# Hybrid encoder trunk: mirrored key rows made by ScalarE and VectorE, and gate transposes placed behind the logits

## Chip, cores and metric

One NeuronCore of a Trainium2 chip runs the whole program. The metric is the device time of one execution in microseconds (us). The kernel takes about 2.9 ms.

## The reference

Two layers (DEPTH = 2) over 1024 tokens of width 1024, all in float32. Each layer normalises x, projects it, runs four token mixers of width 256, gates and merges them, and adds the result to x:

```python
proj = rms_norm(x, norm_g[l]) @ w_in[l]
y_a = dense_attention(...)      # A: latent attention, 4 heads, 1024 x 1024 logits each
y_b = dense_attention(...)      # B: grouped-query attention, 4 query heads on 2 key heads
for gi, (w, r) in enumerate(((128, 1), (512, 4), (2048, 16))):   # C: dilated windows
    o, lse = dilated_group(cq5[:, :, gi], ck5[:, :, gi], cv5[:, :, gi], r, w // (2 * r), dil_bias[gi])
alpha = softmax(lses over the three groups); y_c = sum(alpha * outs)
y_d, _ = banded_attention(...)  # D: windows of +-128 tokens, with a sink per head
y = concatenate([y_a, y_b, y_c, y_d]) * silu(gate_path)
branch = einsum("bsnc,ncd->bsnd", y, w_branch[l])
x = x + sum(sigmoid(merge_logits) * branch, over n) @ w_out[l]
```

A final RMS norm follows the second layer.

## The kernel before

The program is written engine by engine: TensorE, ScalarE, VectorE, GpSimd and the DMA queue of SyncE each have one instruction stream for a layer, in a loop over the two layers, and semaphores tie them together. An engine works strictly in the order written, so an instruction that waits holds up all that stand behind it. There is no scheduler; the order of work is written out by hand.

**Split products.** Projections are float32 products in three terms: each operand is split in a high part and a rest (`wh`, `wl` for weights, `xh`, `xl` for activations), and each tile takes high times high, high times rest and rest times high. One "fill" is the projection of 128 channels for 512 tokens: 24 matmuls (`FILL_MMS`) into one PSUM bank. GpSimd splits each weight tile (lines 2051 and 2053) into one of two buffers.

**Stacks.** For branches B, C and D logits need fewer matmuls because the query stands stacked on 128 partitions: 64 rows of its high part and 64 rows of its rest. The key then has to stand on both halves of the partitions, as a high part (`high`) and a rest (`rest`). A fill of 128 channels holds two heads, one on either half. For a key fill, ScalarE copies the high part of each head to its own 64 rows (`empty_fill`, line 1384), VectorE subtracts to get the rest in its own rows (`stack_rests`, line 1725), and GpSimd later copies high and rest to the other 64 rows (`keys_twice`, line 2072). For a query fill, ScalarE puts the high part in its own rows and VectorE the rest directly in the other rows (line 1722). `STRIDES` = (1, 4, 8): where a group has a stride, the copies write with that stride.

**Branch C.** Six passes of 16 units (a unit is one head of one block of 128 queries): groups of stride 1, 4, 8, two passes each, numbered 0 to 5. While TensorE works on pass k, it spreads the six fills of pass k + 1 over the 16 steps, 10 matmuls a step (`fills_part`, `PART` = 10): first two of keys, then two of queries, then two of values. Behind the first pass they go to two banks in turn (`fill_bank` is 2 + i % 2), and a fill waits until the one before it in its bank is emptied (`wait_fill`): `stack_rest` for keys and queries. `emptied_in(j)` gives the step in which the other engines empty fill j: 3, 5, 8, 10, 12 and 15. A step of TensorE at unit s is: logits(s), value product of unit s - 3 (line 1023), transposes of unit s - 2's probabilities (line 1008), its share of fills (line 892). VectorE at step s: maxima(s) (line 1656), copy of the transposed probabilities of unit s - 2 out of PSUM (line 1852), then `stack_rests` if a fill is due. ScalarE at step s: exponentials (line 1346), the output of unit s - 3 (line 1353), then `empty_fill` if one is due. Logits of unit s wait for the maxima of unit s - 2.

**After branch C** its three groups are combined on VectorE in two halves of four token tiles each (lines 1884 to 1905), with loads from DRAM ahead of each, and the first two fills of branch D (keys) are emptied between the halves. TensorE then transposes the combined rows and VectorE gates them (line 1682).

**Branches A and B** (`dense_attention`) run 32 units each in steps: logits(s) (lines 998, 1000), on odd s the folding of a finished pair (line 1059), transposes of the two halves of the probabilities (line 1039; part 1 of unit s - 2, part 0 of unit s - 1), on even s the product of a pair of units with the values (line 1071). VectorE takes maxima (line 1650), outputs (1671, 1675) and the rests of the probabilities (1814). Six steps after the last unit of a token tile (two tiles at once in A), the tile's output is transposed (`y_transposes`, line 1091) and VectorE multiplies it into the gate path (`gated`, line 1682). All transposes go to banks 4 and 5 in turn, and each waits for the one two before it to be read (`wait_tbank`).

Of the kernel before, what the change touches and what calls it, by code (L numbers as in the profile page):

```python
# [37 lines left out]
HD = 64  # L38
# [102 lines left out]
def build(nc, x, norm_g, w_in, q_norm_g, kv_norm_g, w_q_up, w_kv_up, gqa_q_g, gqa_k_g, win_sink,  # L141
          t5_table, w_branch, w_out, final_g, c_onehot, c_mask, c_rope_a, c_rope_b, c_ident,
          out):
    with ExitStack() as ctx:
# [693 lines left out]
        def _(pe):  # L838
# [8 lines left out]
            with pe.Fori(0, DEPTH) as l:  # L847
# [70 lines left out]
                def wait_operands(p):  # L918

                    if "g" not in p:  # L920
                        pe.wait_ge(t_freed_act, tgroups[p["v_groups"][-1][0]][1])
                    pe.wait_ge(*fill_freed_at[p["fill"] + (3 if "g" in p else 5)])
                    pe.wait_ge(stack_twice, 4 * fill_copy[p["fill"] + 1][2])
                    if p is branches[2]["passes"][0]:
                        pe.wait_ge(*fill_freed_at[p["fill"] + 5])
# [117 lines left out]
                def dense_attention(b):  # L1043
                    u0, u1 = b["span"]
                    y = iter(b["y"])
                    for s, begun, paired, tiles_of in dense_steps(b):
                        for st in tiles_of(s - 6):
                            pe.wait_ge(o_freed_dve, units[s - 6]["o_count"])
                            y_transposes(next(y), yn[:, st % 2, :])
                        if begun(s):  # L1050
# [3 lines left out]
                        if paired(s - 4):  # L1054

                            pair = (s - 4) // 2
                            pe.wait_ge(pair_emptied, pair + 1)
                            for e, v in enumerate(pair_units(pair)):
                                inc(pe.matmul(units[v]["o"], pair_out[:, pair % 2, e * P:(e + 1) * P],
                                              fold[:, :], start=True, stop=True), pv_done)  # L1060
                        if begun(s - 2):
                            transposes_part(s - 2, 1)
# [234 lines left out]
        def _(act):  # L1297
# [7 lines left out]
            with act.Fori(0, DEPTH) as l:  # L1305
# [64 lines left out]
                def empty_fill(p, j, n):  # L1370
# [10 lines left out]
                    for e in range(2):  # L1381
                        own = slice(e * HD, (e + 1) * HD)
                        high = stack_at(p, kind, j, e)[0]
                        inc(act.activation(place(high[own, :]), seen(bank[own, :]), ACT.Copy,
                                           scale=-SCALE if kind == "q" else 1.0), stack_high)

                def empty_values(p, v, n):
# [197 lines left out]
        def _(dve):  # L1585
# [10 lines left out]
            with dve.Fori(0, DEPTH) as l:  # L1596
# [110 lines left out]
                def stack_rests(p, f):  # L1707
# [3 lines left out]
                    if kind == "v":  # L1711
                        return
                    _, count, _ = fill_copy[f]
                    place, seen = fill_tokens(p, half)
                    bank = ps[:, fill_bank[f], :]
                    base = STACKS_B + 2 * (count - 1)
                    for e in range(2):
                        own, other = slice(e * HD, (e + 1) * HD), slice((1 - e) * HD, (2 - e) * HD)
                        high, rest = stack_at(p, kind, j, e)
                        dve.wait_ge(stack_high, base + e + 1)  # L1720
                        if kind == "q":
                            ins = dve.scalar_tensor_tensor(place(rest[other, :]), seen(bank[own, :]), -SCALE,
                                                           place(high[own, :].bitcast(F32)), ALU.mult, ALU.subtract)
                            continue
                        ins = dve.tensor_tensor(place(rest[own, :]), seen(bank[own, :]),
                                                place(high[own, :].bitcast(F32)), ALU.subtract)
                    inc(ins, stack_rest)
# [17 lines left out]
                for b in branches:  # L1745
# [72 lines left out]
                    for s, begun, paired, tiles_of in dense_steps(b) if n < 2 else []:  # L1818
                        for st in tiles_of(s - 6):
                            gated(next(y), st)  # L1820
                        if begun(s):
                            maxima(s, u0)
                        if paired(s - 5):
                            outputs(s - 6)
                            outputs(s - 5)
                        if begun(s - 2):
                            rest_part(s - 2, 1)
                        if begun(s - 1):
                            rest_part(s - 1, 0)
# [190 lines left out]
        def _(pool):  # L2020
# [3 lines left out]
            with pool.Fori(0, DEPTH) as l:  # L2024
# [34 lines left out]

                twices = 0  # L2060

                def keys_twice(p):

                    nonlocal twices
                    pool.wait_ge(w_split, splits)
                    for f in range(p["fill"], p["fill"] + 2):
                        pool.wait_ge(*fill_freed_at[f])
                        place, _ = fill_tokens(p, f - p["fill"])
                        for e in range(2):
                            own, other = slice(e * HD, (e + 1) * HD), slice((1 - e) * HD, (2 - e) * HD)  # L2070
                            for a in stack_at(p, "k", 0, e):
                                inc(pool.tensor_copy(place(a[other, :]), place(a[own, :])), stack_twice)
                                twices += 1
                                pool.wait_ge(stack_twice, twices)

                twice_after = {p["tiles"][0] + (2 if "g" in p else 3): p for b in branches[2:] for p in b["passes"]}
                for t in range(len(tiles)):
                    split(t)
                    splits = t + 1
                    if t in twice_after:  # L2080
                        keys_twice(twice_after[t])
                    if t == branches[0]["gate_tiles"][0]:
# [48 lines left out]
```

## Time and profile before

| | |
|---|---|
| Median of 3 runs | 2898.05 us (2896.93 to 2903.97) |
| Profiled execution: time | 2898.05 us |
| Profiled execution: span | 2895.9 us |
| Granted TensorE clock, mean | 0.98 |
| Busy: TensorE matmuls / VectorE / ScalarE / GpSimd | 94% / 45% / 35% / 25% |

The span runs from the first to the last instruction of the program. Busy time is the union of an engine's instructions. PE stands for TensorE, PEld for its weight loads, DVE for VectorE, ACT for ScalarE, POOL for GpSimd. A granted clock of 1.00 is 2.4 GHz and 0.50 is 1.2 GHz.

### The profile page before, as it was taken

How to read it: one execution, taken by the hardware profiler on the slowest of the kernel's cores; microseconds unless marked ns; L12 is line 12 of the kernel's file. 1: busy time of each engine (PE TensorE's matmuls, PEld its weight loads, DVE VectorE, ACT ScalarE, POOL GpSimd, SP SyncE). 2: the span in 40 equal slices, each digit the busy share in tenths (PEclk: the TensorE clock that was granted, in tenths of full speed). 3: DMA queues.
4: the chain of work that ended last, by engine and by line, in shares of the span. 5: the costliest groups of instructions: out<-in, count | busy, mean ns of one | idle time of the engine just before them, and what ended most of it. 6: DMA issues, size and time to landing. Idle time of an engine off the chain costs nothing.

```text
span 2895.9 us, 36963 instructions
## 1 busy us (share of the span) xinstructions
PE 2720.7 (94%) x13836; PEld 2240.9 (77%) x13836; DVE 1310.1 (45%) x2815; ACT 1022.5 (35%) x2085; POOL 724.5 (25%) x449
## 2 busy tenths in 40 slices
PE   7899999999999989999879999998999999899996
PEld 6677887878888768877776777787888887688875
DVE  3575366522434355523145734585234444455222
ACT  4464116412444425511135631173024443354012
POOL 2100331033434232222220014301333333222231
PEclk9999999999999999999989999999999999999998
DMA  7000210021111221112050011100212113111122
GB/s 241 27 1 10 55 43 19 1 59 45 47 44 41 75 72 30 37 46 95 23 183 15 1 28 46 42 10 10 64 40 52 40 40 103 37 37 37 44 95 80
DMA packets 204194, 146.00 MB, mean 50 GB/s; under 512 B 21688, under 2 KB 187192, under 8 KB 203976
## 3 DMA queue, kind: packets, MB, share of 16 engines
q1 hardware_dynamic: 190188, 137.08, 16.7%
q10 hardware_dynamic: 13824, 6.49, 0.8%
q8 instruction: 114, 1.87, 0.3%
q14 instruction: 68, 0.56, 0.1%
HBM read 124.44 MB, written 27.49 MB: 52 GB/s over the span
## 4 chain that ended last, share of the span: by engine, by line
PE 83%; DVE 9%; ACT 3%; issue 2%; DMA 1%; POOL 1%; SPq 1%; ACTq 0%; POOLq 0%; DVEq 0%; another core or an unknown queue 0%
PE ps L892 21%; PE ps L855 9%; PE ps L856 9%; PE ps L857 9%; PE ps L998 5%; PE ps L1023 4%; PE ps L955 4%; PE ps L956 4%; PE ps L957 4%; PE ps L1071 3%; PE ps L1039 3%; PE ps L1008 2%; DVE pt_slots L1814 2%; PE ps L1000 1%; DVE nm L1650 1%
## 5 line engine op out<-in xcount | busy, mean ns | idle before, releaser
L2051 POOL CAST wh<-wraw 128x1024 fp32r<-128x1024 f32 (+2 forms) x162 | 176.2, 1088 | 2058.8 <-PE ps L857 873.1
L855 PE MATMUL ps<-xh,wh 128*128 128x512 f32 x1120 | 442.1, 395 | 3.0 <-ACT pt_split L1542 2.2
L856 PE MATMUL ps<-xl,wh 128*128 128x512 f32 x1120 | 438.2, 391 | 0.0
L857 PE MATMUL ps<-xh,wl 128*128 128x512 f32 x1120 | 438.1, 391 | 0.0
L2053 POOL TENSOR_TENSOR wl<-wraw,wh 128x1024 fp32r<-128x1024 f32 (+2 forms) x162 | 421.0, 2599 | 13.0
L892 PE MATMUL ps<-xh,wh 128*128 128x512 f32 x864 | 353.9, 410 | 3.1 <-ACT att L1368 1.2
L892 PE MATMUL ps<-xh,wl 128*128 128x512 f32 x864 | 344.4, 399 | 0.0
L892 PE MATMUL ps<-xl,wh 128*128 128x512 f32 x864 | 344.2, 398 | 0.0
L855 PEld LDWEIGHTS ps<-xh,wh 128*128 128x128 f32 x1120 | 212.3, 190 | 47.5 <-ACT pt_split L1542 3.0
L857 PEld LDWEIGHTS ps<-xh,wl 128*128 128x128 f32 x1120 | 211.7, 189 | 44.7
L856 PEld LDWEIGHTS ps<-xl,wh 128*128 128x128 f32 x1120 | 212.1, 189 | 43.2
L1397 ACT ACTIVATE gs<-ps 128x512 f32<-128x512 f32 x96 | 57.3, 599 | 517.5 <-PE ps L857 517.4
L955 PE MATMUL ps<-wh,xh 128*128 128x512 f32 (+1 forms) x512 | 199.1, 389 | 14.6 <-DVE xl L1731 10.1
L1814 DVE TENSOR_TENSOR pt_slots<-ps,pt_slots 128x512 fp32r<-128x512 f32 x256 | 172.1, 687 | 70.1 <-ACT pt_slots L1480 69.6
L956 PE MATMUL ps<-wl,xh 128*128 128x512 f32 (+1 forms) x512 | 197.0, 385 | 0.0
L957 PE MATMUL ps<-wh,xl 128*128 128x512 f32 (+1 forms) x512 | 196.7, 384 | 0.0
L1656 DVE CUSTOM_DVE_ANT_0 prob<-ps,biasb 128x256 f32<-128x256 f32 (+3 forms) x192 | 78.2, 407 | 260.3 <-PE ps L1000 259.1
L892 PEld LDWEIGHTS ps<-xh,wh 128*128 128x128 f32 x864 | 163.5, 189 | 34.8 <-issue 4.9
L892 PEld LDWEIGHTS ps<-xh,wl 128*128 128x128 f32 x864 | 163.3, 189 | 32.5
L892 PEld LDWEIGHTS ps<-xl,wh 128*128 128x128 f32 x864 | 163.7, 189 | 29.1 <-issue 1.0
L1346 ACT ACTIVATE prob<-prob,cst 128x192 f32<-128x192 f32 (+2 forms) x192 | 86.5, 451 | 280.8 <-DVE cst L1656 279.0
L1480 ACT ACTIVATE pt_slots<-ps 128x512 fp32r<-128x512 f32 x256 | 148.3, 597 | 81.9 <-PE ps L1039 76.4
(213 smaller groups left out, 4748.1 us busy)
## 6 DMA issues: line engine op xcount, KB each, us to landing
wraw<-in_w_in_dram SPq DMA_DIRECT2D x128, 512.0 KB, 3.9
xres<-acc SPq DMA_DIRECT2D x2, 4096.0 KB, 15.8
toep<-toep_row SPq DMA_DIRECT2D x32, 256.0 KB, 10.7
wraw<-in_w_branch_dram SPq DMA_DIRECT2D x64, 128.0 KB, 3.9
wraw<-in_w_out_dram SPq DMA_DIRECT2D x16, 512.0 KB, 3.7
acc<-xres SPq DMA_DIRECT2D x16, 512.0 KB, 7.7
dil_out<-cst ACTq DMA_DIRECT2D x96, 66.0 KB, 1.6
att<-dil_out SPq DMA_DIRECT2D x48, 132.0 KB, 2.5
```

The source lines that it names most:

```text
L855: pe.matmul(dst, ah, bh, start=i == 0, stop=False)
L856: pe.matmul(dst, ah, bl, start=False, stop=False)
L857: last = pe.matmul(dst, al, bh, start=False, stop=i == len(ks) - 1)
L892: return pe.matmul(dst, w, x_part, start=m == 0, stop=m == 3 * len(ks) - 1)
L955: pe.matmul(dst, ah, bh, start=first, stop=False, skip_group_check=True)
L956: pe.matmul(dst, ah, bl, start=False, stop=False, skip_group_check=True)
L957: ins = pe.matmul(dst, al, bh, start=False, stop=last, skip_group_check=True)
L998: ins = pe.matmul(dst, u["q"], u["k"][:, c:c + w], start=True, stop=rest is None)
L1480: inc(act.activation(pt_slots[:, x % SLOTS, 0, 4 * part:4 * part + 4, :], ps[:, 4 + g % 2, :].rearrange("p (j t) -> p j t", t=P), ACT.Copy ...
L1814: inc(dve.tensor_tensor(pt_slots[:, slot, 1, some, :], ps[:, 4 + g % 2, :].rearrange("p (j t) -> p j t", t=P), pt_slots[:, slot, 0, some, ...
L2051: inc(pool.tensor_copy(high, raw), w_hi)
L2053: ins = pool.tensor_tensor(rest, raw, high.bitcast(F32), ALU.subtract)
```

## The change

It has two independent parts.

1. The mirrored key rows of branches C and D are no longer copied by GpSimd. ScalarE writes the high part from PSUM to both halves of the partitions (four instead of two operations for a key fill, and one signal `stack_twice` after the fourth), and VectorE writes the rest to both (four instead of two), after a wait for `stack_twice`. TensorE's own wait for `stack_twice` ahead of a pass is taken out. `keys_twice` and its calls are removed from GpSimd's stream.
2. In branches A and B the y transposes stand behind the logits and the folding of their step instead of ahead of them, and VectorE's gating behind its maxima and outputs instead of ahead of them.

```diff
@@ -920,7 +920,6 @@
                     if "g" not in p:
                         pe.wait_ge(t_freed_act, tgroups[p["v_groups"][-1][0]][1])
                     pe.wait_ge(*fill_freed_at[p["fill"] + (3 if "g" in p else 5)])
-                    pe.wait_ge(stack_twice, 4 * fill_copy[p["fill"] + 1][2])
                     if p is branches[2]["passes"][0]:
                         pe.wait_ge(*fill_freed_at[p["fill"] + 5])
 
@@ -1044,9 +1043,6 @@
                     u0, u1 = b["span"]
                     y = iter(b["y"])
                     for s, begun, paired, tiles_of in dense_steps(b):
-                        for st in tiles_of(s - 6):
-                            pe.wait_ge(o_freed_dve, units[s - 6]["o_count"])
-                            y_transposes(next(y), yn[:, st % 2, :])
                         if begun(s):
                             if s - 2 >= u0:
                                 pe.wait_ge(exp_done, s - 1)
@@ -1058,6 +1054,9 @@
                             for e, v in enumerate(pair_units(pair)):
                                 inc(pe.matmul(units[v]["o"], pair_out[:, pair % 2, e * P:(e + 1) * P],
                                               fold[:, :], start=True, stop=True), pv_done)
+                        for st in tiles_of(s - 6):
+                            pe.wait_ge(o_freed_dve, units[s - 6]["o_count"])
+                            y_transposes(next(y), yn[:, st % 2, :])
                         if begun(s - 2):
                             transposes_part(s - 2, 1)
                         if paired(s - 3):
@@ -1383,6 +1382,12 @@
                         high = stack_at(p, kind, j, e)[0]
                         inc(act.activation(place(high[own, :]), seen(bank[own, :]), ACT.Copy,
                                            scale=-SCALE if kind == "q" else 1.0), stack_high)
+                    if kind == "k":
+                        for e in range(2):
+                            own, other = slice(e * HD, (e + 1) * HD), slice((1 - e) * HD, (2 - e) * HD)
+                            high = stack_at(p, kind, j, e)[0]
+                            ins = act.activation(place(high[other, :]), seen(bank[own, :]), ACT.Copy)
+                        inc(ins, stack_twice)
 
                 def empty_values(p, v, n):
                     g, idx, rows = p["v_groups"][v]
@@ -1710,10 +1715,12 @@
                     kind = fill_kind[f]
                     if kind == "v":
                         return
-                    _, count, _ = fill_copy[f]
+                    _, count, twice = fill_copy[f]
                     place, seen = fill_tokens(p, half)
                     bank = ps[:, fill_bank[f], :]
                     base = STACKS_B + 2 * (count - 1)
+                    if kind == "k":
+                        dve.wait_ge(stack_twice, twice)
                     for e in range(2):
                         own, other = slice(e * HD, (e + 1) * HD), slice((1 - e) * HD, (2 - e) * HD)
                         high, rest = stack_at(p, kind, j, e)
@@ -1722,8 +1729,9 @@
                             ins = dve.scalar_tensor_tensor(place(rest[other, :]), seen(bank[own, :]), -SCALE,
                                                            place(high[own, :].bitcast(F32)), ALU.mult, ALU.subtract)
                             continue
-                        ins = dve.tensor_tensor(place(rest[own, :]), seen(bank[own, :]),
-                                                place(high[own, :].bitcast(F32)), ALU.subtract)
+                        for rows in (own, other):
+                            ins = dve.tensor_tensor(place(rest[rows, :]), seen(bank[own, :]),
+                                                    place(high[own, :].bitcast(F32)), ALU.subtract)
                     inc(ins, stack_rest)
 
                 def merged_rest(k):
@@ -1816,13 +1824,13 @@
                                               pt_slots[:, slot, 0, some, :].bitcast(F32), ALU.subtract), t_freed_dve)
 
                     for s, begun, paired, tiles_of in dense_steps(b) if n < 2 else []:
-                        for st in tiles_of(s - 6):
-                            gated(next(y), st)
                         if begun(s):
                             maxima(s, u0)
                         if paired(s - 5):
                             outputs(s - 6)
                             outputs(s - 5)
+                        for st in tiles_of(s - 6):
+                            gated(next(y), st)
                         if begun(s - 2):
                             rest_part(s - 2, 1)
                         if begun(s - 1):
@@ -2057,28 +2065,8 @@
                     pool.wait_ge(var_set, i + 1)
                     inc(pool.tensor_tensor(rstd[:, lo:hi], var[:, lo:hi], halfpow[:, lo:hi], ALU.pow), rstd_set)
 
-                twices = 0
-
-                def keys_twice(p):
-
-                    nonlocal twices
-                    pool.wait_ge(w_split, splits)
-                    for f in range(p["fill"], p["fill"] + 2):
-                        pool.wait_ge(*fill_freed_at[f])
-                        place, _ = fill_tokens(p, f - p["fill"])
-                        for e in range(2):
-                            own, other = slice(e * HD, (e + 1) * HD), slice((1 - e) * HD, (2 - e) * HD)
-                            for a in stack_at(p, "k", 0, e):
-                                inc(pool.tensor_copy(place(a[other, :]), place(a[own, :])), stack_twice)
-                                twices += 1
-                                pool.wait_ge(stack_twice, twices)
-
-                twice_after = {p["tiles"][0] + (2 if "g" in p else 3): p for b in branches[2:] for p in b["passes"]}
                 for t in range(len(tiles)):
                     split(t)
-                    splits = t + 1
-                    if t in twice_after:
-                        keys_twice(twice_after[t])
                     if t == branches[0]["gate_tiles"][0]:
                         power(0, 0, 2 * ST)
                     if t == branches[0]["merge_tiles"][4]:
```

## Rows read from the trace of the kernel before

**Rows 1.** The page's first lines: span; busy time, share and instructions by engine.
```profile
span 2895.9 us, 36963 instructions
...
PE 2720.7 (94%) x13836; PEld 2240.9 (77%) x13836; DVE 1310.1 (45%) x2815; ACT 1022.5 (35%) x2085; POOL 724.5 (25%) x449
```

**Rows 2.** TensorE's waits: line, for whom, total us, times, longest us.
```profile
PE ps L1091 <- DVE gs L1682: 19.5, 6, 9.4
...
PE ps L1023 <- DVE ptsb L1852: 7.2, 17, 0.5
...
PE ps L892 <- DVE yl L1722: 1.1, 2, 0.6
```

**Rows 3.** Groups by line: GpSimd's copies of key rows; count, busy us, mean ns, idle.
```profile
L2072 POOL CAST bk_stack<-bk_stack 64x512 fp32r<-64x512 f32 x64 | 55.1, 860 | 4.1
```

**Rows 4.** Timelines of VectorE and GpSimd, 1003 to 1082 us: start, length, instruction, [idle before].
```profile
1007.10 0.19 DVE L1884 TENSOR_TENSOR ptsb<-att 128x16 f32<-128x16 f32 x1 [12.76 <-DMA att<-dil_out]
...
1027.13 0.57 DVE L1884 TENSOR_TENSOR ptsb<-att 128x16 f32<-128x16 f32 x1 [5.79 <-DMA att<-dil_out]
...
1023.68 5.34 POOL L2072 CAST bk_stack<-bk_stack 64x512 fp32r<-64x512 f32 x8
```

**Rows 5.** ScalarE's stack copies (line 1384): ns min/median/max, first and last start.
```profile
L1384 ACT ACTIVATE bk_stack<-ps x32: 575/832/1103, 718.0 to 2441.4; 64x512 fp32r<-64x512 f32 x32
```

**Rows 6.** VectorE's query rests in branch D (line 1722), the same columns.
```profile
L1722 DVE SCALAR_TENSOR_TENSOR att_split<-ps,att_split x16: 683/689/694, 1044.8 to 2481.2; 64x512 fp32r<-64x512 f32 x16
```

**Rows 7.** Timelines of ScalarE, VectorE, TensorE around a key fill in pass 1.
```profile
767.83 1.07 ACT L1384 ACTIVATE gs_split<-ps 64x512 fp32r<-64x512 f32 x1
...
768.93 1.07 DVE L1725 TENSOR_TENSOR gs_split<-ps,gs_split 64x512 fp32r<-64x512 f32 x1 [0.69 <-ACT gs_split L1384]
...
771.47 0.42 DVE L1852 COPY ptsb<-ps 128x256 f32<-128x256 f32 x1
...
773.49 0.56 PE L1023 MATMUL ps<-att,ptsb 128*128 128x64 f32 x4
```

**Rows 8.** The same two points (ScalarE's start, TensorE's product) in passes 0, 2, 4.
```profile
718.02 1.20 ACT L1384 ACTIVATE bk_stack<-ps 64x512 fp32r<-64x512 f32 x2
...
723.69 0.56 PE L1023 MATMUL ps<-rows_buf,ptsb 128*128 128x64 f32 x4
...
818.20 2.20 ACT L1384 ACTIVATE bk_stack<-ps 64x512 fp32r<-64x512 f32 x2
...
823.99 0.58 PE L1023 MATMUL ps<-rows_buf,ptsb 128*128 128x64 f32 x3
...
924.32 1.07 ACT L1384 ACTIVATE bk_stack<-ps 64x512 fp32r<-64x512 f32 x1
...
928.93 0.33 PE L1023 MATMUL ps<-rows_buf,ptsb 128*128 128x64 f32 x2
```

**Rows 9.** Stretches: length, PE PEld DVE ACT POOL busy (x), clock, DMA share, GB/s.
```profile
1345.40:1350.30 4.90, 0.01 (x1) 0.00 (x0) 4.87 (x5) 4.85 (x6) 3.22 (x1) 0.85 0.08 15
1350.40:1355.60 5.20, 5.15 (x12) 4.12 (x13) 5.20 (x5) 2.26 (x3) 0.00 (x0) 0.50 0.21 81
```

**Rows 10.** Timelines of TensorE and VectorE at a y transpose in branch A.
```profile
180.48 0.41 PE L1091 MATMUL ps<-ident,rows_buf 128*128 128x128 f32 x2 [1.10 <-DVE pt_slots L1814]
180.73 1.88 PE L998 MATMUL ps<-acc 96*128 96x512 f32 x4
...
182.84 1.04 PE L1039 MATMUL ps<-ident,prob 128*128 128x128 f32 x8
...
182.65 1.23 DVE L1650 TENSOR_REDUCE nm<-ps 128x1 f32<-128x1024 f32 x1 [1.29 <-PE ps L998]
```

**Rows 11.** The same in branch B.
```profile
489.49 0.41 DVE L1682 TENSOR_TENSOR gs<-ps,gs 128x256 f32<-128x256 f32 x1
489.82 1.22 DVE L1650 TENSOR_REDUCE nm<-ps 128x1 f32<-128x1024 f32 x1
...
489.99 1.04 PE L1039 MATMUL ps<-ident,prob 128*128 128x128 f32 x8
```

## The prediction, made before the changed kernel was run

> **What bounds the kernel now.** I read the page's first lines, then TensorE's list of waits, then the timelines around each place that the diff touches. TensorE is busy 94% of a span of 2895.9 us; VectorE, ScalarE and GpSimd have more than half of the span free [rows 1]. So work can be added to those three for nothing as long as no result comes late for TensorE, and every microsecond of a result that comes late is paid in full. The list of waits says how close it is: TensorE waits for VectorE's gating (line 1682) 19.5 us, almost all of it in one wait per layer, and 17 times, never over 0.5 us, for the copy of transposed probabilities (line 1852); it has waited twice, 0.6 us at most, for a bank that VectorE's residual frees (line 1722) [rows 2]. GpSimd's copies of key rows are in no such wait. The profiled execution took 2898.05 us, 2.15 more than its span, and is itself the median of the three runs, so the sum is made on 2898.05.
>
> **Part one: who doubles the keys.** The diff removes 112 GpSimd casts; the commonest form, 64 of them, has 55.1 us of busy time [rows 3]. TensorE never waited for their result, so taking them off the queue, and taking away TensorE's wait for them, gives nothing by itself. What the casts did cost is at the start of the second half of branch C's combination: with a burst of eight casts running from 1023.68 to 1029.02, VectorE's small operations that begin at 1027.13 take 0.57 us where the same one took 0.19 at 1007.10 [rows 4]. The three groups there (lines 1884 to 1887) lose some 1.3 us, and this chain is what the wait at line 1682 is for. That is 2 x 1.3 = 2.6 us off.
>
> The page "SBUF — State Buffer" of the Trainium skill (Who interferes with whom) says that a VectorE tensor_tensor with both inputs in SBUF contends with GpSimd's reads. The stretched operation has just that form, so trace and page agree. By the page the residuals themselves, with one input in PSUM, would not have been slowed, and have nothing to win.
>
> What is added: each key fill gets two more ScalarE copies and two more VectorE subtractions, and all VectorE residuals of a key fill now wait until all four ScalarE copies are done, where before the first ran beside the second copy. In place (branch C, groups with stride) a copy takes 1.1 us, in the unstrided ones 0.6 [rows 5, 7]. That the rows cross to the other 64 partitions should cost nothing: the query residuals cross and take 0.69 us [rows 6]; on ScalarE no row shows it, and I take the price of the uncrossed form.
>
> Where this lies: a fill is emptied inside a step of the pass before. VectorE does, in order, step s: maxima, copy of step s-2's probabilities, residuals; then step s+1: maxima, copy. TensorE needs that last copy for the value product (line 1023) of step s+2. It also needs the residual earlier: the passes of branch C use two banks, so the last two matmuls of step s+1's share of fills start a bank that the residual must have freed. Both waits end within a fraction of a microsecond of each other, so I count one.
>
> Now: ScalarE starts at 767.83, VectorE's residuals at 768.93, its late copy ends at 771.89, and TensorE wants it at 773.49: 1.60 us to spare. After: four copies end at 767.83 + 4.4 = 772.23; then the stretch from residual to late copy (771.89 - 768.93 = 2.96) plus two more subtractions (2 x 1.09) ends at 777.37. TensorE stands still for 777.37 - 773.49 = 3.9 us [rows 7]. This is pass 1 of branch C, which empties the fills of pass 2. The others, by their first key fill [rows 8]: in passes 2 and 3, which are alike, 818.20 + 9.54 = 827.74 against 823.99: 3.75; in pass 4, whose steps are shorter, 924.32 + 9.4 = 933.7 against 928.93: 4.8; in pass 0, which empties unstrided fills, 718.02 + 6.05 (four copies of 0.6, four subtractions of 0.7, and 0.8) = 724.07 against 723.69: 0.4. Pass 5 has no key fill beside it. Each of the five has two key fills, two steps apart, and the second starts its chain from the shifted step, so it stalls alike. Per layer 2 x (0.4 + 3.9 + 3.75 + 3.75 + 4.8) = 33.2; for two layers 66 us. Steps after the second fill have spare time again, so nothing is handed on to the query fills.
>
> Pass 0's own fills come without attention beside them, and ends them well ahead of its first logits. In branch D eight more operations fall between the two halves of the combination, 2.8 us on VectorE; VectorE waits there 5.79 us for a DMA [rows 4], which covers them. If that cover were gone it would be 2.8 per layer.
>
> **The clock.** A stall of this length costs twice. From 1345.4 to 1350.3 TensorE has nothing to do, and in the 5.2 us behind it the granted clock is 0.50, which is 1.2 instead of 2.4 GHz [rows 9]: 2.6 us of work lost. After a first key fill such a loss makes the second's stall shorter by as much, so I count it once for each of the 8 pairs with stride, at between 0 and 2.6 us; I take 1.75, nearer the row, because these stalls are a little shorter: 14 us.
>
> The Trainium skill's "TensorE: Matmul & The Clock Gate" (What's actually happening) says that the clock follows how busy the array has been; the trace agrees. Without that rule the sum would be 14 us less.
>
> **Part two: the y transposes move behind the logits.** VectorE's gating moves behind the maxima with them. Branch A (two tiles at once, three times per layer inside the span of units; the fourth has no logits): now the second pair waits 1.10 us for a residual, logits follow at 180.73, their maxima at 182.65 (1.92 later), the next transposes at 182.84 [rows 10]. After, the logits take the place of the first pair, which began at 180.48 - 1.10 - 0.41 = 178.97; maxima begin at 180.9 and end at 182.1, the first gating (0.41) ends at 182.5, and the transposes that need its bank start there: 0.35 earlier. 6 x 0.35 = 2 us off, between 0 and 1.1 each. Branch B (one tile, six times per layer): gating ran at 489.49, ahead of the maxima, and cost TensorE nothing; the second four of the eight transposes from 489.99 need its bank [rows 11]. After, it runs behind 1.22 us of maxima and ends at about 491.15 instead of 489.9; TensorE would get there at 490.4. That is 0.75 us, of which some 0.3 comes back where TensorE waits now in the following step: 0.45 x 12 = 5 us on, between 0 and 0.75 each.
>
> **Sum.** 2898.05 - 2.6 + 66 + 14 - 2 + 5 = 2978.5; the second fills of the stride passes have slightly less to spare than the first, so I put it at 2979 us.
>
> **Rivals.**
> 1. The stalls come but the clock holds (or a query fill recovers some): without the 14 us, 2965; if also only half of the stalls show, because TensorE's own queue moves the late product to where it harms less, 2930. For it: no clock loss follows the waits of 1 us in branch A. Against it: rows 9.
> 2. The clock falls behind both fills of each pair and the second stall is not shortened: 16 x 2.6 = 42 in place of 14, so 3005.
> 3. All is covered: the three engines are half idle [rows 1]. It needs the chain to grow by less than the 1.60 us to spare, where I count 5.5. Then what remains is -2.6 - 2 + 5: 2898, no change.
> 4. Faster: GpSimd's bursts cost VectorE 1.3 us not in two places but in each of their 14 (seven passes, two layers), and VectorE's time is what TensorE waits for. 14 x 1.3 = 18 off: 2880. It decides from the point where the growth of the chain is below 1.60 us; and it speaks against it that TensorE's short waits for line 1852, 7.2 us in all [rows 2], leave room for less than half of it.
>
> **How the numbers follow.** Forecast as summed, 2965 to 2995: 0.58. Stalls dearer, by the second rival or by copies that cost more when they cross partitions: 0.12. Cheaper by the first: 2930 to 2965, 0.17; 2907 to 2930, 0.04. Third: 0.05. Fourth: 0.04. A change of under 0.3% (8.7 us) is about what cannot be told from none. The range from 2945 to 3005 leaves out some 0.2. Faster 0.04, same 0.05, slower 0.91.
>
> **What would show it.** In the profile after: ScalarE's line of stack copies with twice the key rows; VectorE's key residuals starting 4.4 us after ScalarE's first copy; TensorE idle 3 to 5 us twice in each of passes 1 to 4 of branch C, put down to line 1852's copy or to the key residual, with a granted clock of 0.50 behind some; VectorE at the second half of the combination at 0.19 us per small operation and TensorE's wait there 1.3 shorter; branch A's waits at line 1091 gone, and a new wait of under 1 us for the gating in B. I am wrong if TensorE's wait for these copies stays under 1 us, which would mean that I misread the order in VectorE's queue or the slack.

## The result, and the profile after

| | before | after |
|---|---|---|
| Median | 2899.72 us (4 runs, 2896.93 to 2903.97) | 2978.06 us (4 runs, 2974.19 to 2979.92) |
| Profiled span | 2895.9 us | 2973.6 us |
| Ratio | | 1.0272, 95% interval 1.0252 to 1.0292 |

The change makes the kernel 2.7% slower, 78 us. Lines have moved: 1022 after is 1023 before (value product), 997 is 998, 1038 is 1039, 1090 is 1091; 1383 and 1389 are ScalarE's copies to own and other rows; 1733 is the key residual, 1860 the copy of transposed probabilities, 1687 the gating.

The page of the profile after begins:
```profile
span 2973.6 us, 36963 instructions
...
PE 2750.3 (92%) x13836; PEld 2261.9 (76%) x13836; DVE 1353.9 (46%) x2871; ACT 1070.9 (36%) x2141; POOL 626.2 (21%) x337
```
Against [rows 1] TensorE executes the same 13836 matmuls, and is busy 29.6 us longer with them, which is already a hint at a lower clock; ScalarE and VectorE have 56 more operations each and are still far from busy, GpSimd has 112 fewer.

TensorE's list of waits after (line, for whom, total us, times, longest):
```profile
PE ps L1022 <- DVE ptsb L1860: 27.3, 25, 2.9
...
PE ps L892 <- DVE bk_stack L1733: 16.7, 6, 4.6
PE ps L1038 <- DVE gs L1687: 15.4, 18, 0.9
PE ps L1090 <- DVE gs L1687: 14.7, 6, 8.3
...
PE ps L892 <- POOL wl L2061: 7.2, 2, 3.6
PE ps L892 <- DVE att_split L1733: 6.9, 2, 3.5
```
The copy of line 1860 was 7.2 us in waits of at most 0.5 and is 27.3 in waits of up to 2.9; the three rows of line 892 are new, 30.8 us in ten waits, each for a bank that the key residual frees. One row is put down to GpSimd's weight split, which in the pass shown below happens to end at 779.57, just when TensorE starts and 0.15 us after the residual. It is not what TensorE needs there: in the profile before TensorE had started this fill at 772.81, and the same split ran only from 773.11 to 776.64. The wait of line 1090 for the gating is 4.8 us shorter than in [rows 2], and line 1038 has a new one.

Where the time went, by stretches: branch A from first to last logits, B, and C, both layers, first before, then after (stretch: length, PE PEld DVE ACT POOL busy (x), clock, DMA share, GB/s).
```profile
134.12:253.35 119.23, 115.09 (x652) 82.26 (x652) 87.11 (x148) 72.81 (x135) 0.59 (x1) 1.00 0.02 5
449.59:548.08 98.49, 93.79 (x651) 80.73 (x652) 83.88 (x147) 71.93 (x135) 2.89 (x1) 1.00 0.03 8
707.63:989.20 281.57, 278.31 (x1534) 235.23 (x1534) 112.85 (x364) 128.48 (x356) 98.11 (x75) 1.00 0.17 44
...
2139.47:2421.05 281.58, 278.32 (x1534) 235.22 (x1534) 112.86 (x364) 128.51 (x356) 98.08 (x75) 1.00 0.18 44
```
```profile
133.02:251.09 118.07, 114.53 (x651) 82.32 (x652) 86.79 (x148) 72.72 (x135) 0.58 (x1) 1.00 0.02 5
447.27:548.39 101.12, 93.57 (x652) 81.11 (x652) 84.28 (x147) 72.16 (x135) 2.89 (x1) 1.00 0.03 8
708.77:1031.58 322.81, 293.35 (x1533) 245.19 (x1534) 131.29 (x383) 147.79 (x376) 57.58 (x35) 0.95 0.15 39
...
2180.56:2502.25 321.69, 293.71 (x1534) 245.52 (x1534) 131.16 (x384) 147.56 (x376) 57.59 (x35) 0.95 0.15 39
```
Branch C is 41.2 and 40.1 us longer, 81.4 in all: more than the whole loss. Of it, TensorE's idle time (length less PE busy) rises from 3.3 to 29.5 and 28.0 us, 50.9 in both layers, and its busy time by 15.0 and 15.4, 30.4 for the same matmuls at a clock of 0.95 instead of 1.00. Branch B is 2.6 longer, branch A 1.2 shorter.

The passes of branch C's first layer, before and after:
```profile
707.63:754.57 46.94, 46.94 (x266) 40.31 (x266) 17.51 (x55) 18.07 (x55) 15.06 (x15) 1.00 0.17 43
754.57:804.67 50.10, 49.59 (x284) 42.20 (x283) 22.16 (x62) 22.96 (x61) 19.14 (x15) 1.00 0.16 43
...
911.28:957.31 46.03, 44.68 (x243) 37.58 (x242) 18.43 (x58) 21.25 (x60) 18.61 (x15) 1.00 0.17 46
```
```profile
708.77:757.57 48.80, 47.48 (x266) 40.35 (x266) 19.98 (x59) 20.40 (x59) 10.14 (x7) 1.00 0.16 41
757.57:817.81 60.24, 53.34 (x285) 44.73 (x283) 26.10 (x66) 27.10 (x65) 10.24 (x7) 0.94 0.14 36
...
942.09:999.70 57.61, 49.08 (x244) 40.61 (x242) 22.30 (x62) 25.50 (x64) 9.58 (x7) 0.91 0.14 36
```
The rows are passes 0, 1 and 4. Pass 5, which has no key fills beside it, has not moved (31.89 and 31.88 us); pass 0 with unstrided fills loses 1.9, the strided ones 10.1, 9.9, 7.8 and 11.6 (passes 1 to 4).

One key fill of pass 1, timelines of ScalarE, VectorE and TensorE (compare [rows 7]):
```profile
770.82 1.07 ACT L1383 ACTIVATE gs_split<-ps 64x512 fp32r<-64x512 f32 x1
771.92 1.08 ACT L1383 ACTIVATE att_split<-ps 64x512 fp32r<-64x512 f32 x1
773.03 1.05 ACT L1389 ACTIVATE gs_split<-ps 64x512 fp32r<-64x512 f32 x1
774.09 1.09 ACT L1389 ACTIVATE att_split<-ps 64x512 fp32r<-64x512 f32 x1
...
775.21 2.10 DVE L1733 TENSOR_TENSOR gs_split<-ps,gs_split 64x512 fp32r<-64x512 f32 x2 [3.97 <-ACT att_split L1389]
777.32 2.10 DVE L1733 TENSOR_TENSOR att_split<-ps,att_split 64x512 fp32r<-64x512 f32 x2
...
779.80 0.42 DVE L1860 COPY ptsb<-ps 128x256 f32<-128x256 f32 x1
...
779.57 0.47 PE L892 MATMUL ps<-xh,wh 128*128 128x512 f32 x1 [3.60 <-POOL wl L2061]
...
791.32 1.07 PE L1022 MATMUL ps<-att,ptsb 128*128 128x64 f32 x4 [2.81 <-DVE ptsb L1860]
```
The four copies run one behind the other for 4.4 us, VectorE stands idle for 3.97 of it (in [rows 7] it was 0.69), its four subtractions end at 779.42, and TensorE's next fill starts 0.15 behind that, after 3.60 us of nothing. Copies that cross the partitions (1.05 and 1.09 us) cost what the others do (1.07 and 1.08). The second key fill (the last line) ends in a wait of 2.81 for the copy of probabilities.

The clock behind these two stalls, TensorE's stretches at and behind each:
```profile
775.90:779.40 3.50, 0.07 (x1) 0.00 (x0) 3.46 (x4) 0.00 (x0) 3.22 (x2) 1.00 0.00 0
781.10:784.50 3.40, 3.40 (x11) 2.64 (x10) 0.42 (x1) 3.28 (x6) 0.00 (x0) 0.50 0.60 166
787.70:791.30 3.60, 0.81 (x5) 0.53 (x4) 3.54 (x7) 0.42 (x2) 0.00 (x0) 1.00 0.00 0
791.40:794.70 3.30, 3.30 (x11) 2.87 (x12) 0.54 (x3) 1.01 (x5) 0.00 (x0) 0.50 0.11 25
```
Both stalls, the one of 3.6 us and the one of 2.8, are followed by more than 3 us at 0.50, 1.2 GHz. Over both layers TensorE stands still 3.5 to 4.6 us at each of the eight first key fills with stride, and the clock falls behind all eight. At the eight second fills it is 0.9 to 2.9 us, and the clock falls behind five of them; behind the others, of 2.45, 2.23 and 0.89 us, it stays at 1.00.

Between C and D (compare [rows 4]), VectorE and GpSimd:
```profile
1068.46 0.19 DVE L1892 TENSOR_TENSOR ptsb<-att 128x16 f32<-128x16 f32 x1 [2.81 <-DMA att<-dil_out]
...
1071.11 6.48 DVE L1909 TENSOR_TENSOR att<-att,ptsb 128x1024 f32<-128x1024 f32 x3
...
1080.14 0.76 DVE L1687 TENSOR_TENSOR gs<-ps,gs 128x256 f32<-128x256 f32 x2
...
1073.31 3.20 POOL L2061 TENSOR_TENSOR wl<-wraw,wh 128x1024 fp32r<-128x1024 f32 x1
```
The small operation is back at 0.19 and the added subtractions are covered by the wait for the DMA, which shrank from 5.79 to 2.81. But the three large products still take 6.48 us, beside GpSimd's split; an experiment below is about that.

### The profile page after: what moved, and what is told of

It is laid out like the page before. It is cut to its first block, busy times and chain, and to the rows that moved or that the text cites. A ratio compares the mean times of both kernels' runs of the same rounds, so it can differ in the third digit from the quotient of the medians.

```text
span 2973.6 us, 36963 instructions
## 1 busy us (share of the span) xinstructions
PE 2750.3 (92%) x13836; PEld 2261.9 (76%) x13836; DVE 1353.9 (46%) x2871; ACT 1070.9 (36%) x2141; POOL 626.2 (21%) x337
## 4 chain that ended last, share of the span: by engine, by line
PE 79%; DVE 8%; ACT 5%; issue 4%; DMA 1%; POOL 1%; SPq 1%; ACTq 0%; POOLq 0%; DVEq 0%; another core or an unknown queue 0%
PE ps L892 19%; PE ps L855 9%; PE ps L857 9%; PE ps L856 9%; PE ps L997 5%; PE ps L1070 4%; PE ps L1038 4%; PE ps L954 4%; PE ps L955 4%; PE ps L956 4%; PE ps L1022 3%; PE ps L1007 2%; PE ps L999 2%; SPq L733 1%; DVE nm L1655 1%
## 5 line engine op out<-in xcount | busy, mean ns | idle before, releaser
L855 PE MATMUL ps<-xh,wh 128*128 128x512 f32 x1120 | 441.7, 394 | 3.0 <-ACT pt_split L1547 2.2
L857 PE MATMUL ps<-xh,wl 128*128 128x512 f32 x1120 | 437.8, 391 | 0.0
L892 PE MATMUL ps<-xh,wh 128*128 128x512 f32 x864 | 362.6, 420 | 33.9 <-DVE bk_stack L1733 16.7
L892 PE MATMUL ps<-xh,wl 128*128 128x512 f32 x864 | 353.0, 409 | 0.0
L892 PEld LDWEIGHTS ps<-xh,wh 128*128 128x128 f32 x864 | 168.6, 195 | 70.5 <-issue 29.6
L954 PE MATMUL ps<-wh,xh 128*128 128x512 f32 (+1 forms) x512 | 198.8, 388 | 14.6 <-DVE xl L1739 10.1
L892 PEld LDWEIGHTS ps<-xl,wh 128*128 128x128 f32 x864 | 169.0, 196 | 30.4 <-issue 1.0
## 6 DMA issues: line engine op xcount, KB each, us to landing
toep<-toep_row SPq DMA_DIRECT2D x32, 256.0 KB, 10.8
```

Source lines behind the costliest of these rows:

```text
L855: pe.matmul(dst, ah, bh, start=i == 0, stop=False)
L857: last = pe.matmul(dst, al, bh, start=False, stop=i == len(ks) - 1)
L892: return pe.matmul(dst, w, x_part, start=m == 0, stop=m == 3 * len(ks) - 1)
L954: pe.matmul(dst, ah, bh, start=first, stop=False, skip_group_check=True)
```

## The experiments

Unless said otherwise each stands against the kernel before, with the y transposes where they were before. The runs of before beside them had medians of 2898.3 to 2898.8 us. `stage C` below is the length of branch C from first to last logits, and idle and busy are TensorE's.

**Part one alone.** The diff without its moved `y_transposes` and `gated`.

> Part one alone: the keys are mirrored by ScalarE and VectorE, the y transposes stand where they stood before. Theory (the longer chain of a key fill stalls TensorE in branch C): the profile after shows branch C 81 us longer in two layers and the way from C to D 5 us shorter, so about 2899.7 + 76 = 2976 us, 2970 to 2980, with the same stalls as in the profile after. Rival (the new order of the y transposes feeds back into branch C or is itself a large part of the loss): under 2965 us.

Measured 2976.56 us, ratio 1.0279 (1.0254 to 1.0304); stage C is 323.46 and 321.23 us. So part one is the whole loss, and the order of the y transposes does not reach into branch C.

**The same operations, by head.** No operation more or less than in the run before; ScalarE's order and VectorE's wait are changed:

```diff
                     for e in range(2):
...
-                        inc(act.activation(place(high[own, :]), seen(bank[own, :]), ACT.Copy, ...), stack_high)
-                    if kind == "k":
-                        for e in range(2):
...
-                            ins = act.activation(place(high[other, :]), seen(bank[own, :]), ACT.Copy)
-                        inc(ins, stack_twice)
+                        ins = act.activation(place(high[own, :]), seen(bank[own, :]), ACT.Copy, ...)
+                        if kind == "k":
+                            ins = act.activation(place(high[other, :]), seen(bank[own, :]), ACT.Copy)
+                        inc(ins, stack_high)
...
-                    if kind == "k":
-                        dve.wait_ge(stack_twice, twice)
```

> Part one alone, with the same operations in another order: ScalarE writes both halves for the first head and signals, then both for the second; VectorE subtracts both halves of the first head while ScalarE works on the second. Same work, chain of a strided key fill 6.6 us instead of 8.8. Theory (what costs is the length of the chain beyond TensorE's slack of about 5 us): first stalls of 3.4 to 4.5 us fall to 1.2 to 2.4 us, second stalls to under 1 us, little half clock, 2905 to 2925 us. Rival (the added operations themselves cost, by occupying ScalarE and VectorE): unchanged, 2970 to 2980 us.

Measured 2929.15 us, ratio 1.0114 (1.0094 to 1.0134): 47 us of the 78 are gone with the same work. It lies 4 us above what I expected, and the second stalls, expected under 1 us, are up to 2.3. TensorE's waits:
```profile
PE ps L1022 <- DVE ptsb L1855: 17.8, 22, 2.3
...
PE ps L892 <- DVE bk_stack L1728: 7.9, 4, 2.5
...
PE ps L892 <- DVE att_split L1728: 5.7, 4, 1.5
```
The waits for the bank fall from 4.6 and 3.5 at the longest to 2.5 and 1.5, by about the 2.2 us by which the chain is shorter. So the waits follow the chain and not the load. The second stall depends on the clock as well. In pass 1 the first is 1.49 us, the clock stays at 1.00, and the second is longer, 2.31; in pass 4 the first is 2.53, the clock falls behind it, and the second is only 0.89.

**In turns.** ScalarE copies the other rows of a head only when VectorE has subtracted that head's own rows, so the two always work on different heads:

```diff
+                            act.wait_ge(own_rest, 2 * twice - 1 + e)
+                            inc(act.activation(place(high[other, :]), seen(bank[own, :]), ACT.Copy), stack_twice)
...
+                        inc(dve.tensor_tensor(place(rest[own, :]), ...), own_rest)
+                    if kind == "k":
+                        for e in range(2):
...
+                            dve.wait_ge(stack_twice, 2 * twice - 1 + e)
+                            ins = dve.tensor_tensor(place(rest[other, :]), ...)
```

> Part one alone, the same operations again, in turns: while ScalarE copies one head's half VectorE subtracts the other's, so that the chain of a strided fill is five operations long, 5.5 us. Theory of the chain: stalls of 0.5 to 1.5 us per key fill in branch C, no half clock behind them, and the 5 us between C and D kept: 2897 to 2910 us. Rival (the added work itself): 2970 to 2980 us.

Measured 2914.14 us, ratio 1.0047 (1.0031 to 1.0063), 4 us above the range. Stage C is 291.01 us, 9.4 longer than before, and its granted clock is 1.00. The longest waits are 1.6 us for the copy and 1.8 for the bank, both in pass 4, whose steps are shorter.

Letting VectorE run without any such wait was not tried: ScalarE and VectorE would then read the same rows of one PSUM bank at once. The Trainium skill's "PSUM — Partial Sum Buffer" (PSUM bank collisions raise a hardware error) says that two engines may not do that in one bank and one quadrant of partitions; no run here shows it.

**ScalarE's half of the work only.** As in turns, but VectorE subtracts only its own rows, GpSimd mirrors the rest, and a key bank is free at ScalarE's last read.

```diff
-                            fill_freed_at.append((stack_rest, rests))
+                            k_fills = sum(x == "k" for x in fill_kind)
+                            fill_freed_at.append((stack_twice, k_fills) if kind == "k" else
+                                                 (stack_rest, rests - k_fills))
...
-                            for a in stack_at(p, "k", 0, e):
+                            for a in stack_at(p, "k", 0, e)[1:]:
```

> Only ScalarE doubles its part (the high parts, in turns with VectorE), GpSimd still mirrors the rests, VectorE does what it did before; a key bank is free when ScalarE has read it last, 4.4 us after its first copy instead of 3.3. Theory of the chain: VectorE's late copy is as early as before and the bank comes before TensorE wants it: no stall over 0.5 us, 2893 to 2902 us. Rival (added work on ScalarE costs by itself): half of the loss, about 2935 us.

Measured 2900.22 us, ratio 1.0001 (0.9991 to 1.0012). ScalarE's 56 added copies cost next to nothing: stage C is 282.31 us, 0.7 more than before.

The same stretch, stage C of the first layer, in part one alone, by head, in turns, and with ScalarE's half:
```profile
710.15:1033.61 323.46, 294.09 (x1534) 246.03 (x1534) 131.42 (x384) 148.03 (x376) 57.62 (x35) 0.95 0.15 39
```
```profile
707.73:1008.72 300.99, 284.83 (x1534) 238.75 (x1534) 131.86 (x384) 147.92 (x376) 57.74 (x35) 0.98 0.16 42
```
```profile
711.90:1002.91 291.01, 280.20 (x1533) 235.40 (x1534) 133.18 (x383) 148.99 (x376) 57.73 (x35) 1.00 0.17 43
```
```profile
711.41:993.72 282.31, 278.68 (x1533) 235.38 (x1534) 114.33 (x363) 147.00 (x376) 78.34 (x55) 1.00 0.18 44
```

| chain of a strided key fill | before, 3.3 us | ScalarE's half, 3.3 (bank 4.4) | in turns, 5.5 | by head, 6.6 | part one, 8.8 |
|---|---|---|---|---|---|
| stage C, first layer | 281.57 | 282.31 | 291.01 | 300.99 | 323.46 |
| idle | 3.3 | 3.6 | 10.8 | 16.2 | 29.4 |
| busy | 278.3 | 278.7 | 280.2 | 284.8 | 294.1 |

The chains are counted in operations of 1.1 us; the key fill of the full change shown above takes 8.6 us, from 770.82 to 779.42. The last three have the same operations on every engine. Idle time rises with the chain. Busy time, in which the clock shows, rises by 1.9 us in turns, whose longest stall is 1.8 us, and clearly by head (2.5) and in part one alone. The length of a stall alone does not decide it: by head, one of 1.41 us in the second layer is followed by the half clock and one of 2.28 us is not.

**Which of the two waits.** Part one alone, with VectorE's key residuals one step later, behind the copy that the value product needs:

```diff
-                                    if i == emptied_in(j):
+                                    if i == emptied_in(j) + (j < 2):
                                         stack_rests(after, after["fill"] + j)
```

> Part one alone, but VectorE takes the rests of a key fill one step later, behind the copy that TensorE's value product waits for. The copy is then never late, and only the wait for the bank is left. Theory (both waits end almost together at the first fill; at the second the bank is wanted a little later than the copy): first stalls stay at 3.3 to 4.5 us or grow a little, second stalls fall by 0.5 to 1 us or more, all at line 892 and none at line 1022; 2955 to 2975 us. Rival (the copy alone was what cost, the bank would be free in time): under 2930 us.

Measured 2957.29 us, in a single run; part one alone had 2972.69 to 2985.73. The waits of line 1022 for the copy are back at 6.0 us, none over 0.5, and line 892's have grown:
```profile
PE ps L892 <- DVE bk_stack L1733: 25.2, 10, 4.6
...
PE ps L1022 <- DVE ptsb L1860: 6.0, 14, 0.5
```
The first stalls are as long as they were, 3.5 to 4.6 us: there bank and copy were late by nearly the same amount, and freeing one of them wins nothing. The second stalls are 0.95 to 1.98 us, now for the bank, and the clock does not fall behind any of them. Stage C is 19 us shorter over both layers, 9 of it idle time and 10 busy time.

**Part two alone.**

> Part two alone: y transposes and gating moved in A and B, key rows mirrored by GpSimd. Theory: branch A is 1.2 us per layer shorter and branch B 2.6 us per layer longer, as in the profile after, so about 3 to 4 us more, 2901 to 2905 us. Rival (it is neutral or a gain, and all of the loss is in part one): 2897 to 2900 us.

Measured 2900.34 us, ratio 1.0002 (0.9991 to 1.0012), just below the 2901 to 2905 expected and not told from no change. The stretches tell it: branch A 118.08 (119.23 before), branch B 101.10 (98.49), first layer; the second has the same B, and A 118.91 at a clock of 0.99. With the old order A takes 120.03 to 120.48 us at that clock in the profiles of the other runs, so the gain in A is at least 1.1 us in either layer. Here is one step of each from the profile of the full change (compare [rows 10, 11]), TensorE and, in between, VectorE's gating in B:
```profile
181.32 1.06 PE L1038 MATMUL ps<-ident,prob 128*128 128x128 f32 x8 [0.90 <-DVE gs L1687]
182.22 1.88 PE L997 MATMUL ps<-acc 96*128 96x512 f32 x4
...
488.76 0.41 DVE L1687 TENSOR_TENSOR gs<-ps,gs 128x256 f32<-128x256 f32 x1
...
489.32 0.63 PE L1038 MATMUL ps<-ident,prob 128*128 128x128 f32 x4 [0.83 <-DVE gs L1687]
```
In A a wait of 0.90 for the gating takes the place of one of 1.10 for a residual; in B a wait of 0.83 is new, six times per layer.

**Part one for branch D alone** (the added operations under `"g" not in p`, GpSimd keeps branch C).

> Part one for branch D alone: branch C keeps GpSimd's copies, the two key fills of D are doubled by ScalarE and VectorE between the halves of the combination. Theory (the added work is covered there by a wait for a DMA, and VectorE's small operations are no longer stretched by GpSimd's burst): 1.3 to 2.7 us per layer less, 2894 to 2897 us, with line 1884's second operation at 0.19 us. Rival (the shorter way from C to D in the profile after comes from something in branch C): no change, 2899 to 2900 us.

Measured 2895.75 us, ratio 0.9994 (0.9985 to 1.0003): a gain of 3 us by the medians, not told from none by the runs. The mechanism is there, line 1884's operation at 0.19 us.

**GpSimd's casts doubled.** TensorE waits for twice the count.

```diff
-                                inc(pool.tensor_copy(place(a[other, :]), place(a[own, :])), stack_twice)
+                                for _ in range(2):
+                                    inc(pool.tensor_copy(place(a[other, :]), place(a[own, :])), stack_twice)
```

> The kernel before with each of GpSimd's 112 copies of key rows done twice. Theory (they cost only where VectorE works with two SBUF operands on the path, between C and D): 0 to 4 us per layer more there, nothing in the passes of branch C: 2900 to 2908 us. Rival (each of the 14 bursts costs VectorE time that TensorE waits for): about 18 us more, 2918 us.

Measured 2897.93 us, ratio 0.9995 (0.9984 to 1.0006), below the range expected: twice as many casts cost the kernel nothing. Between C and D, where I expected more, the profile has VectorE's products and GpSimd's doubled burst:
```profile
1032.41 4.62 DVE L1901 TENSOR_TENSOR att<-att,ptsb 128x1024 f32<-128x1024 f32 x3
...
1024.69 14.36 POOL L2073 CAST bk_stack<-bk_stack 64x512 fp32r<-64x512 f32 x16
```
The products take 4.62 us beside casts and 6.5 beside the weight split, which the longer burst had pushed behind them. From the DMA's landing to the first gating it is even 11.93 us instead of 12.97. That pointed to the split.

**The split held.** The kernel before, with one wait on GpSimd:

```diff
                 for t in range(len(tiles)):
+                    if t == branches[3]["gate_tiles"][0]:
+                        pool.wait_ge(yn_set, 2)
                     split(t)
```

> The kernel before, with one wait added on GpSimd: the split of the first gate tile of branch D, which ran beside VectorE's products of the second half (line 1901, 6.5 us), waits until that half is done. TensorE wants the tile some 11 us later. Theory (two engines with two SBUF operands stretch each other, and this split cost VectorE 3 us where its copies of key rows cost 1.3): line 1901 takes 3.5 us there, TensorE's wait is 3 us shorter per layer, 2892 to 2895 us against 2898.8. Rival (the products are slow by themselves): no change, 2898 to 2900 us.

Measured 2890.06 us, ratio 0.9982 (0.9970 to 0.9993), 12 runs from 2886.77 to 2900.06; by its median it is 2 us below the range expected. VectorE's products, GpSimd's cast, and TensorE's wait for the gating, which was 19.5 us in all and 9.4 at the longest [rows 2]:
```profile
1031.67 3.50 DVE L1901 TENSOR_TENSOR att<-att,ptsb 128x1024 f32<-128x1024 f32 x3
...
1037.81 1.04 POOL L2051 CAST wh<-wraw 128x1024 fp32r<-128x1024 f32 x1 [8.41 <-DVE prob L1905]
...
PE ps L1091 <- DVE gs L1682: 13.1, 6, 6.6
```
3.50 us with GpSimd quiet, 6.5 with its split beside it. Here again the rule of "SBUF — State Buffer" in the Trainium skill (Who interferes with whom), that a VectorE operation with two SBUF inputs contends with GpSimd's reads, agrees with the trace: 3.0 us of 6.5.

In these places VectorE's operation ends only once GpSimd's instruction has. In the profile of the full change the split meets VectorE's small operations of the first half instead:
```profile
1051.44 2.42 POOL L2061 TENSOR_TENSOR wl<-wraw,wh 128x1024 fp32r<-128x1024 f32 x1
...
1051.92 2.14 DVE L1905 TENSOR_TENSOR ptsb<-ptsb 128x16 f32<-128x16 f32 x3
```
The three take 0.34 us when GpSimd is quiet. Here the first of them lasts until 1053.90, 0.04 us after GpSimd's instruction has ended, and the other two take their usual 0.16. In the same way line 1884's 0.57 us in [rows 4] end 0.03 us after the cast beside it, and in the kernel before the longest product, of 3.36 us, ends at 1036.41, 1.08 us after GpSimd's subtraction of 3.19. So a small operation can lose many times its own length.

**The gains together.** Branch D's keys by ScalarE and VectorE, y transposes moved in branch A alone, the split held.

> The parts that looked like gains together: keys of branch D alone doubled by ScalarE and VectorE, and the y transposes behind the logits in branch A alone. Theory: -1.3 to -2.7 us per layer and -1.2 us per layer: 2892 to 2896 us. Rival: gains this small are taken back by the next wait, 2898 to 2900 us.

Without the held split: 2893.97 us, ratio 0.9988 (0.9979 to 0.9997), within the range expected.

> Everything that gained, together: keys of branch D alone doubled by ScalarE and VectorE, y transposes behind the logits in branch A alone, and the split held as above. Theory: -1.5, -1.2 and -3 us per layer, 2886 to 2890 us. Rival (TensorE meets the next wait, for the weights or for the rests of the keys): 2891 us or more.

Measured 2889.23 us, ratio 0.9972 (0.9963 to 0.9981), 11 runs: the fastest version here by its ratio, though its interval overlaps that of the held split alone.

## Why the prediction came out where it did

2979 us was forecast and 2978.06 measured. The mechanism was the one named: the chain from fill to late result, and the clock behind it. In branch C 80 us were forecast (66 for stalls and 14 for the clock) and 81.4 measured. The closeness owes something to luck: the size of a clock loss, 1.75 us, was picked between 0 and 2.6, and outside branch C the sum has nearly nothing (-2.6 - 2 + 5) where the profiles show 3.7 us less.

- **GpSimd's copies.** Forecast 2.6 us off. From the DMA's landing to the first gating it is 1040.10 - 1027.13 = 12.97 us before and 1080.14 - 1068.46 = 11.68 after: 1.3 per layer, as forecast. That TensorE had never waited for their result held.
- **Cover between C and D.** Right: the added 2.8 us fell into the wait for the DMA.
- **Price of a crossing ScalarE copy.** Taken as that of the uncrossed form, 1.1 us; measured 1.05 to 1.09.
- **First stalls.** Forecast 3.9, 3.75, 3.75 and 4.8 us in passes 1 to 4; measured 3.6, 3.5, 3.5 and 4.6. They end as a wait for the bank, not for the copy, which the text had put within a fraction of a microsecond; the experiment with later residuals bears it out.
- **Second stalls and the clock.** The two terms must be read together. The 66 us let the second fill stall like the first; the paragraph on the clock then says that a clock loss behind the first makes the second stall shorter by as much, and counts one loss for each pair. Spelt out, that is 66 - 14 = 52 us of idle time and 2 x 14 = 28 us of clock. Measured are 50.9 and 30.4. In pass 1 the second stall is 2.8 us and not 3.6, and the link itself shows in the experiment by head: the second stall is longer than the first where the clock held, and much shorter where it fell. What the sum had wrong is how often and how much: the clock fell behind 13 of the 16 stalls and not all, at 2.3 us each instead of 1.75.
- **Unstrided fills.** Forecast 2 x 0.4 us per layer; pass 0 is 1.9 longer.
- **y transposes.** Forecast -2 in A and +5 in B, both layers together. Measured 1.2 less in the first layer of A, and in the second 0.35 less at a clock of 0.99 (at least 1.1 less than the old order takes at that clock); 2 x 2.6 more in B. The reasons were right: in A the logits run where TensorE had waited, and in B the gating behind the maxima hands the bank back later.
- **The rivals.** That the clock holds is refuted by its fall behind 13 stalls; that the second stall is not shortened, by second stalls of 0.9 to 2.9 us; that all is covered, by the waits; that each of GpSimd's bursts costs what TensorE waits for, by the doubled casts, which changed nothing. "Dearer crossing copies" did not occur.

What stays open: the stages between the branches differ from profile to profile by up to 3 us where no instruction changed (C to D is 90.6 and 91.1 us before, 88.1 in both layers after, of which only 1.3 is accounted for). Of the rest in the first layer, 0.65 us is an earlier landing of the first half's DMA and 0.2 is VectorE's first half, where the split now meets small operations instead of the products. Why the landing moves is not shown.

## What to carry to other kernels

Before moving work to engines that are half idle, ask how long the chain is from the producer to the one who waits, and how much TensorE has to spare at that very point: here 1.6 us of slack met 5.5 us more of chain, and the same operations in three orders cost 78, 31 and 16 us. If two engines share an operand and cannot read it together, let them take turns on its halves rather than one after the other. And count a stall of 3.5 us or more, as here, on TensorE twice: once as idle time and once as the half clock behind it. Of the shorter second stalls some were followed by it and some not.

## What the runs showed that was not expected

The largest gain found has nothing to do with the change. GpSimd's weight split ran beside VectorE's products of two SBUF operands and stretched them from 3.50 to 6.5 us, more than the burst of eight casts cost (1.3 us), and one wait added on GpSimd takes 0.18% off the kernel (interval 0.07% to 0.30%). It could be seen in the profile before: the twelve products of line 1901 there take between 1.21 and 3.36 us each for the same shape, the short ones with GpSimd quiet.
